# Cross attention of a two-layer trunk: inverse roots on VectorE instead of ScalarE, a new order on ScalarE, and norms' squares in PSUM

## The chip, the cores and the metric

The kernel runs on one core of one Trainium2 chip. The metric is the device time of one execution in microseconds (us). The core has five engines that each work through a queue of their own: TensorE (PE; its weight loads are listed as PEld), VectorE (DVE), ScalarE (ACT), GpSimd (POOL) and SyncE (SP), which here only issues DMAs. They hand work to each other through semaphores.

## What is computed

The reference is a decoder trunk of two layers on 512 positions of 1024 channels, in float32. The part that the change touches is the cross attention, with 4 heads of 128 channels and 256 memory positions, and the sums of squares of the norms:

```python
def _rms_norm(x, g):
    xf = x.astype(jnp.float32)
    y = xf * lax.rsqrt(jnp.mean(xf * xf, axis=-1, keepdims=True) + EPS)
    return (y * g.astype(jnp.float32)).astype(x.dtype)

def _memory_cross_attention(h, mem_n, wq, wkv, q_g, k_g, wo):
    ...
    q = _rms_norm((h @ wq).reshape(B, T, X_HEADS, X_HEAD_DIM), q_g)
    k, v = jnp.split(mem_n @ wkv, 2, axis=-1)
    ...
    s = jnp.einsum('bthd,bmhd->bhtm', q, k).astype(jnp.float32) / math.sqrt(X_HEAD_DIM)
    p = jax.nn.softmax(s, axis=-1)
    o = jnp.einsum('bhtm,bmhd->bthd', p.astype(v.dtype), v)
    return o.reshape(B, T, X_HEADS * X_HEAD_DIM) @ wo

for l in range(DEPTH):
    h = h + 0.5 * _swiglu(_rms_norm(h, norm_ffn1[l]), ffn1_wi[l], ffn1_wo[l])
    ...
    h = h + _memory_cross_attention(_rms_norm(h, norm_xattn[l]), ...)
    h = h + 0.5 * _swiglu(_rms_norm(h, norm_ffn2[l]), ffn2_wi[l], ffn2_wo[l])
```

## The kernel before

**Units.** Every large product is made of units: one unit is 128 output channels for all 512 positions, in one of the four PSUM banks of `pg`. A weight tile of 128 x 1024 is loaded into `raw` by SP, rounded to a short float `wH` by ScalarE (`split`, run ahead of its use by three units through `ahead`), and the rest `wL` is formed by GpSimd (L656). The activations are held in the same two parts. TensorE then does three matmuls for each of 8 slices (L707, L710, L713): 24 matmuls of 512 columns to a unit. PE works through the units in a fixed order written out by hand, and smaller pieces of work are put between the matmuls of a unit: `every(3, piece)` calls `piece(p)` after every third matmul, with p counting from 0, so p = 2 comes after 9 matmuls.

**Norms.** `norm` on ScalarE and VectorE adds the residual into `xT` (L1776 or, after the cross attention, L2356), splits it with its gain (L1262, L1744), squares each of the 8 slices on ScalarE (`square`, L1300) into one of the two halves of `sq` in SBUF, and sums the squares on VectorE into `sacc` (first L1752, a copy, then seven adds, L1754). `sq_used` and `sq_done` couple the two engines. After the last add VectorE drains and raises `stat_in` (L1732). A matmul with ones (`stat`, L749) then sums over the partitions. For the feed-forward part behind the cross attention (statistic 15) this matmul stands inside the second unit, after its 14th matmul (L796). Its root is taken on ScalarE (L1325) and its reciprocal on VectorE (L1737).

**Cross attention.** The query units U_XQ to U_XQ+3, one to a head, are followed by `by_token` (L734), 48 matmuls that make the values of the memory. For each head h, in this order:
- `x_query` (VectorE, L2292) copies the query out of `pg` and `x_square` (ScalarE, L1636) squares it into `sq`.
- `x_norms` (PE) sums the squares by position into 4 columns of bank `pT`. For head 0 it first does the same for the sum of squares of the residual (L1123), which waits for `stat_in`. The sums for the heads are L1127.
- `x_mean` (VectorE, L2298 to L2302) makes the variance, 128 x 4 numbers, in SBUF. `x_root` (ScalarE, L1640) takes its root.
- `x_scores` (PE, L1139) makes the scores in bank pair `pS`, once the exponentials of the head before have left it (`x_exp`). `x_max` (VectorE, L2309) takes their maxima, then the reciprocal of the root (L2313) and their product (L2315).
- `x_exps` (ScalarE, L1647) makes four exponentials of 128 x 256 with their sums. `x_weigh` (VectorE, L2321, L2325) divides by the sums.
- `x_turned` (PE, L829 on `prob`) transposes the result in two halves through `pT`; each is copied out by `x_turned_out` (ScalarE, L1262, `big<-pA`) before `pT` can be written again (`xst_out` counts this).

PE puts this beside units: in query unit j, the norms of head j-1 at p = 2, its scores at p = 3, the halves of head j-2 at p = 4 and 6. Beside the values: norms and scores of head 3 at p = 2 and 3, the halves of head 2 at p = 5 and 8, the first half of head 3 at p = 13, and its second half after all 48 matmuls. Then come the products with the values (L1162) and the output units (L1223 to L1225).

The order on ScalarE is written by hand (L1669 to L1704): the roots, exponentials, squares, copies of halves and the `ahead` splits of later weights stand in one queue, so whatever stands behind a waiting instruction waits too. All the places where ScalarE needs Sqrt after Exp or Exp after Sqrt load a table first (ACT_TABLE_LOAD).

## Time and profile before

| | us |
|---|---|
| median of 3 runs | 2668.67 (2668.64 to 2677.4) |
| the profiled execution, its own time | 2668.24 |
| its span in the trace | 2666.5 |
| PE busy in the span | 2626.6 (99%) |
| VectorE, ScalarE, GpSimd busy | 1142.3, 1089.0, 1231.0 |

The span runs from the first to the last instruction of the trace; 1.7 us of the execution lie around it. The two layers take about half each; the cross attention of layer 0 lies at 897 to 963 us, that of layer 1 at 2218 to 2284 us. A view named in the text is either a part of the profile's page or an answer drawn from the trace: the waits (who waited for whom), the timeline (instructions in order of time, with the idle time of the engine in front of them in brackets), or the list of one line's instructions.

### The profile page before, as it was taken

How to read it: one execution, taken by the hardware profiler on the slowest of the kernel's cores; microseconds unless marked ns; L12 is line 12 of the kernel's file. 1: busy time of each engine (PE TensorE's matmuls, PEld its weight loads, DVE VectorE, ACT ScalarE, POOL GpSimd, SP SyncE). 2: the span in 40 equal slices, each digit the busy share in tenths (PEclk: the TensorE clock that was granted, in tenths of full speed). 3: DMA queues.
4: the chain of work that ended last, by engine and by line, in shares of the span. 5: the costliest groups of instructions: out<-in, count | busy, mean ns of one | idle time of the engine just before them, and what ended most of it. 6: DMA issues, size and time to landing. Idle time of an engine off the chain costs nothing.

```text
span 2666.5 us, 35749 instructions
## 1 busy us (share of the span) xinstructions
PE 2626.6 (99%) x12597; PEld 2105.8 (79%) x12597; DVE 1142.3 (43%) x1813; ACT 1089.0 (41%) x1674; POOL 1231.0 (46%) x616
## 2 busy tenths in 40 slices
PE   8999999999999999999999999999999999999999
PEld 7888888866778778888888888887667787788887
DVE  3221258966535542121331212698664364421212
ACT  5322242367644554222342222424675445532222
POOL 4444456772234344444444444577522353444443
PEclk9999999999999999999999999999999999999999
DMA  4334334321233223333333343333212332333332
GB/s 136 103 95 119 99 95 111 76 60 51 59 87 113 81 79 111 95 95 98 92 103 95 95 123 93 105 103 72 60 50 58 99 107 79 87 103 95 97 100 79
DMA packets 474694, 243.75 MB, mean 91 GB/s; under 512 B 41052, under 2 KB 466886, under 8 KB 474566
## 3 DMA queue, kind: packets, MB, share of 16 engines
q1 hardware_dynamic: 474542, 242.04, 32.3%
q8 instruction: 80, 1.31, 0.2%
q14 instruction: 48, 0.39, 0.0%
q10 hardware_dynamic: 24, 0.01, 0.0%
HBM read 237.79 MB, written 2.10 MB: 90 GB/s over the span
## 4 chain that ended last, share of the span: by engine, by line
PE 63%; issue 17%; POOL 9%; DVE 4%; POOLq 3%; ACT 3%; DVEq 1%; DMA 1%; ACTq 0%; SPq 0%
PE pg L707 19%; PE pg L710 18%; PE pg L713 18%; POOL wL L656 9%; PE pA L1004 1%; POOLq L683 1%; PE pA L829 1%; PE pA L951 1%; POOLq L685 1%; PE pg L734 1%; DVE convb L1894 1%; ACT wH L1262 1%; PE pg L1225 1%; PE pg L1223 1%; PE pg L1224 1%
## 5 line engine op out<-in xcount | busy, mean ns | idle before, releaser
L656 POOL TENSOR_TENSOR wL<-raw,wH 128x1024 fp32r<-128x1024 f32 (+1 forms) x472 | 1088.7, 2308 | 1402.0 <-ACT wH L1262 1398.4
L1262 ACT ACTIVATE wH<-raw 128x1024 fp32r<-128x1024 f32 (+1 forms) x472 | 477.3, 1012 | 1128.5 <-PE pg L713 959.9
L707 PE MATMUL pg<-gxH,wH 128*128 128x512 f32 (+1 forms) x2288 | 896.0, 392 | 1.8 <-DVE big L1961 0.8
L713 PE MATMUL pg<-gxH,wL 128*128 128x512 f32 (+1 forms) x2288 | 892.2, 390 | 0.0
L710 PE MATMUL pg<-gxL,wH 128*128 128x512 f32 (+1 forms) x2288 | 887.3, 388 | 0.0
L707 PEld LDWEIGHTS pg<-gxH,wH 128*128 128x128 f32 x2288 | 429.9, 188 | 101.8 <-issue 14.7
L713 PEld LDWEIGHTS pg<-gxH,wL 128*128 128x128 f32 x2288 | 429.9, 188 | 89.6 <-issue 4.4
L710 PEld LDWEIGHTS pg<-gxL,wH 128*128 128x128 f32 x2288 | 430.0, 188 | 87.2 <-issue 3.5
L713 PE MATMUL pg<-hH,wL 128*128 128x512 f32 x1008 | 398.3, 395 | 0.0
L707 PE MATMUL pg<-hH,wH 128*128 128x512 f32 x1008 | 398.1, 395 | 0.0
L710 PE MATMUL pg<-hL,wH 128*128 128x512 f32 x1008 | 396.0, 393 | 0.0
L1776 DVE SCALAR_TENSOR_TENSOR xT<-pg,xT 128x512 f32<-128x512 f32 x112 | 77.3, 691 | 374.9 <-PE pg L713 374.7
L710 PEld LDWEIGHTS pg<-hL,wH 128*128 128x128 f32 x1008 | 189.2, 188 | 50.8 <-issue 12.5
L707 PEld LDWEIGHTS pg<-hH,wH 128*128 128x128 f32 x1008 | 189.5, 188 | 38.3 <-issue 2.3
L713 PEld LDWEIGHTS pg<-hH,wL 128*128 128x128 f32 x1008 | 189.4, 188 | 36.1
L1786 DVE TENSOR_TENSOR tb<-pg,rstd 128x512 f32<-128x512 f32 x88 | 60.8, 691 | 235.5 <-PE pg L713 234.7
L1791 DVE TENSOR_TENSOR pA<-pg,tmp 128x512 f32<-128x512 f32 x88 | 61.6, 700 | 224.4 <-PE pg L713 222.0
L1894 DVE SCALAR_TENSOR_TENSOR pA<-convb,par,pA 128x512 f32<-128x512 f32 x158 | 114.3, 752 | 7.4 <-issue 0.8
L1788 DVE TENSOR_TENSOR tmp<-pA,rstd 128x512 f32<-128x512 f32 x88 | 60.9, 692 | 125.1 <-ACT pA L1336 125.1
L1795 DVE TENSOR_TENSOR hL<-pA,hH 128x512 f32 x88 | 60.9, 692 | 90.8 <-ACT hH L1262 90.8
L1262 ACT ACTIVATE sq<-pA 128x512 f32<-128x512 f32 (+1 forms) x112 | 59.1, 528 | 99.2 <-PE pA L829 69.3
L684 POOL TENSOR_TENSOR convb<-convb,wsn 128x512 f32<-128x512 f32 x60 | 85.0, 1416 | 9.1 <-issue 0.4
(270 smaller groups left out, 2219.7 us busy)
## 6 DMA issues: line engine op xcount, KB each, us to landing
raw<-in_ffn_wi SPq DMA_DIRECT2D x352, 256.0 KB, 3.1
raw<-in_w_in SPq DMA_DIRECT2D x200, 256.0 KB, 3.2
raw<-in_ffn_wo SPq DMA_DIRECT2D x128, 256.0 KB, 3.0
raw<-in_ffn_wo SPq DMA_DIRECT2D x64, 192.0 KB, 2.6
raw<-in_xkv SPq DMA_DIRECT2D x32, 256.0 KB, 3.0
raw<-in_w_out SPq DMA_DIRECT2D x32, 256.0 KB, 3.0
raw<-in_sgu_out SPq DMA_DIRECT2D x32, 128.0 KB, 2.3
raw<-in_conv_out SPq DMA_DIRECT2D x32, 128.0 KB, 2.2
```

Of the source, the lines that this page charges most:

```text
L656: pool.tensor_tensor(wL[:, s % 4, 0:n, :], raw[:, s % 2, 0:n, :], wH[:, s % 4, 0:n, :].bitcast(F32), ALU.subtract)\
L684: pool.tensor_tensor(o, o, term, ALU.add)
L707: mm(o, wH[:, s, k, :], rh(k), start=(k == 0), stop=False)
L710: mm(o, wH[:, s, k, :], rl(k), start=False, stop=False)
L713: last = mm(o, wL[:, s, k, :], rh(k), start=False, stop=(k == kt - 1))
L1262: return act.activation(o, i, ACT.Copy, **kw)
L1776: STT(xT[:, k, :], bank, by, xT[:, k, :], ALU.mult, ALU.add).then_inc(evac, 1)
L1786: TTt(tb[:, 0, :], bank, rstd[:, :], ALU.mult).then_inc(evac, 1)
L1788: TTt(sr, ffn_sil, rstd[:, :], ALU.mult)
L1791: TTt(ffn_hid, bank, sr, ALU.mult).then_inc(evac, 1)
L1795: TTt(hL[:, slot, :].rearrange(flat), ffn_hid, hH[:, slot, :].rearrange(flat).bitcast(F32), ALU.subtract).then_inc(hid_l, 1)
L1894: STT(to, cin[:, j, k:k + T], w, o, ALU.mult, ALU.add)
```

## The change

1. `x_root`, its semaphore and the reciprocal L2313 go. `x_mean` makes the inverse root on VectorE: a first value from the bits of the variance (half of them subtracted from a constant, as integers), and two rounds of refinement. One operation and a wait become ten operations with a drain between them, on 128 x 4 numbers. Each of them has one operand in PSUM (`x_var`, `x_sqr`, slices of bank `pO`). The maxima go to PSUM too (`x_neg`).
2. The squares of `norm` go to two PSUM banks (`sqp`) instead of `sq`.
3. On ScalarE the exponentials of a head come before the second copy and the square of the next ones, and two `ahead` splits change place.
4. On PE the pieces beside query units 2 and 3 come one p later (norms 3, scores 4, halves 5 and 7). Those beside unit 1 and beside the values stay.
5. The matmul of statistic 15 comes after the 18th matmul of its unit instead of the 14th.

```diff
-        xnm = sb("xnm", [P, 4, TT])
+        xq2 = sb("xq2", [P, 4, TT])
...
+        x_var, x_sqr, x_neg = [pO[:, 16 * i:16 * i + 16].rearrange("p (h c) -> p h c", h=4)
+                               for i in range(3)]
...
+        sqp = (pA[:, 1, :], pA[:, 3, :])
...
-                                 between=within(14, lambda: stat(l, s_norm, ones))
+                                 between=within(18, lambda: stat(l, s_norm, ones))
...
                 def beside_queries(j, p):
                     if j >= 1:
-                        if p == 2:
+                        if p == (2 if j == 1 else 3):
                             x_norms(j - 1)
-                        if p == 3:
+                        if p == (3 if j == 1 else 4):
                             x_scores(j - 1)
                     if j >= 2:
-                        if p == 4:
+                        if p == 5:
                             x_turned(j - 2, 0)
-                        if p == 6:
+                        if p == 7:
                             x_turned(j - 2, 1)
...
-                    act.activation(sq[:, k % 2, :], xT[:, k, :], ACT.Square).then_inc(sq_done, 1)
+                    act.activation(sqp[k % 2], xT[:, k, :], ACT.Square).then_inc(sq_done, 1)
...
-                def x_root(h):
-                    act.wait_ge(xst_out, risen(xst_out, l, XSTEP["z", h] + 1))
-                    act.activation(xsc[:, h, :], xsc[:, h, :], ACT.Sqrt).then_inc(x_rt, 1)
...
                 x_square(0)
                 ahead(l, U_XQ + 1)
-                x_root(0)
                 x_exps(0)
                 x_square(1)
                 ahead(l, U_XQ + 2)
-                x_root(1)
                 x_turned_out(0, 0)
+                x_exps(1)
                 x_turned_out(0, 1)
                 x_square(2)
-                x_exps(1)
                 ahead(l, U_XQ + 3)
-                x_root(2)
                 x_turned_out(1, 0)
+                x_exps(2)
                 x_turned_out(1, 1)
                 x_square(3)
-                x_exps(2)
                 ahead(l, U_XV)
-                x_root(3)
+                ahead(l, U_XV + 1)
                 x_turned_out(2, 0)
-                ahead(l, U_XV + 1)
                 x_exps(3)
                 x_turned_out(2, 1)
                 ahead(l, U_XV + 2)
-                ahead(l, U_XV + 3)
                 x_turned_out(3, 0)
                 x_rows(0)
                 x_rows(1)
                 x_turned_out(3, 1)
+                ahead(l, U_XV + 3)
                 x_high(0)
...
-                        dve.tensor_copy(sacc[:, :], sq[:, 0, :]).then_inc(sq_used, 1)
+                        dve.tensor_copy(sacc[:, :], sqp[0]).then_inc(sq_used, 1)
                     else:
-                        TTt(sacc[:, :], sacc[:, :], sq[:, k % 2, :], ALU.add).then_inc(sq_used, 1)
+                        TTt(sacc[:, :], sacc[:, :], sqp[k % 2], ALU.add).then_inc(sq_used, 1)
...
                     if h == 0:
-                        TS(xvar[:, :], pT[:, 0:4], 1.0 / D, EPS, ALU.mult, ALU.add)
+                        TS(xvar[:, :], pT[:, 0:4], EPS / D, EPS * EPS, ALU.mult, ALU.add)
                         dve.drain()
-                        TS(xvar[:, :], xvar[:, :], EPS, None, ALU.mult)
-                        dve.drain()
-                    STT(xsc[:, h, :], pT[:, 4:8], 1.0 / XDH, xvar[:, :], ALU.mult, ALU.add)\
+                    v, r, y = x_var[:, h, :], x_sqr[:, h, :], xsc[:, h, :]
+                    STT(v, pT[:, 4:8], 1.0 / XDH, xvar[:, :], ALU.mult, ALU.add)\
                         .then_inc(xst_out, 1)
+                    dve.drain()
+                    TS(y.bitcast(I32), v.bitcast(I32), -0.5, 1597463007.0, ALU.mult, ALU.add)
+                    dve.drain()
+                    TTt(r, v, y, ALU.mult)
+                    dve.drain()
+                    TTt(r, r, y, ALU.mult)
+                    dve.drain()
+                    TS(xq2[:, h, :], r, -10.0 / 3, None, ALU.add)
+                    dve.drain()
+                    TTt(r, r, xq2[:, h, :], ALU.mult)
+                    dve.drain()
+                    STT(y, r, 5.0, y, ALU.add, ALU.mult)
+                    dve.drain()
+                    TTt(r, v, y, ALU.mult)
+                    dve.drain()
+                    STT(r, r, -0.5 * 27 / 512, y, ALU.mult, ALU.mult)
+                    dve.drain()
+                    STT(y, r, 1.5 * 3 / 8, y, ALU.add, ALU.mult)
...
-                        dve.tensor_reduce(xnm[:, h, 2 * half:2 * half + 2],
+                        dve.tensor_reduce(x_neg[:, h, 2 * half:2 * half + 2],
                                           pS[:, half, :].rearrange("p (c m) -> p c m", c=2),
                                           AX_X, ALU.max, negate=True)
-                    dve.wait_ge(x_rt, risen(x_rt, l, h + 1))
-                    dve.reciprocal(xsc[:, h, :], xsc[:, h, :])
                     dve.drain()
-                    TTt(xb[:, h, :], xnm[:, h, :], xsc[:, h, :], ALU.mult).then_inc(x_b, 1)
+                    TTt(xb[:, h, :], x_neg[:, h, :], xsc[:, h, :], ALU.mult).then_inc(x_b, 1)
```

## Rows read from the trace of the kernel before

**Rows 1.** The page, its first line and part 1: busy time of TensorE.
```profile
span 2666.5 us, 35749 instructions
...
PE 2626.6 (99%) x12597; PEld 2105.8 (79%) x12597; DVE 1142.3 (43%) x1813; ACT 1089.0 (41%) x1674; POOL 1231.0 (46%) x616
```

**Rows 2.** The waits of PE: for whom, us in total, times, longest.
```profile
PE pA L829 <- ACT prob L1262: 6.3, 4, 2.4
...
PE pA L1139 <- ACTq L1650: 5.6, 4, 1.4
...
PE pA L749 <- DVEq L1732: 1.9, 2, 1.0
...
PE pA L829 <- ACT big L1262: 1.0, 2, 0.5
PE pA L1123 <- DVEq L1732: 0.9, 2, 0.5
PE pA L1127 <- ACT sq L1636: 0.8, 2, 0.4
```

**Rows 3.** Timeline of PE, layer 0: start us, us, engine line op [idle before].
```profile
909.56 0.39 PE L710 MATMUL pg<-hL,wH 128*128 128x512 f32 x1
909.79 0.39 PE L713 MATMUL pg<-hH,wL 128*128 128x512 f32 x1
910.23 1.02 PE L1127 MATMUL pA<-ones,sq 128*128 128x1 f32 x8
...
911.89 1.89 PE L1139 MATMUL pA<-kT,qT 128*128 128x256 f32 x8
914.31 0.60 PE L829 MATMUL pA<-ident,prob 128*128 128x128 f32 x4
...
919.36 0.95 PE L1127 MATMUL pA<-ones,sq 128*128 128x1 f32 x8
...
930.09 0.95 PE L1127 MATMUL pA<-ones,sq 128*128 128x1 f32 x8
...
936.47 0.60 PE L829 MATMUL pA<-ident,prob 128*128 128x128 f32 x4
...
943.85 0.63 PE L829 MATMUL pA<-ident,prob 128*128 128x128 f32 x4 [0.81 <-DVE prob L2325]
```

**Rows 4.** Timeline of ACT, layer 0: a square, copies of halves, exponentials, a split.
```profile
909.45 0.63 ACT L1636 ACTIVATE sq<-qT 128x512 f32<-128x512 f32 x1
...
914.95 0.60 ACT L1262 ACTIVATE big<-pA 128x512 f32<-128x512 f32 x1 [2.40 <-PE pA L829]
...
939.96 0.56 ACT L1647 ACTIVATE prob<-pA,xb,xsc 128x256 f32<-128x256 f32 x1
...
942.36 0.60 ACT L1262 ACTIVATE big<-pA 128x512 f32<-128x512 f32 x1
942.85 1.05 ACT L1262 ACTIVATE wH<-raw 128x1024 fp32r<-128x1024 f32 x1
```

**Rows 5.** Timeline of DVE, layer 0.
```profile
897.53 2.71 DVE L1754 TENSOR_TENSOR sacc<-sacc,sq 128x512 f32<-128x512 f32 x1
...
902.87 0.16 DVE L2298 TENSOR_SCALAR xvar<-pA 128x4 f32<-128x4 f32 x1 [1.80 <-PE pA L1127]
903.11 2.04 DVE L2300 TENSOR_SCALAR xvar<-xvar 128x4 f32<-128x4 f32 x1
...
913.82 1.29 DVE L2309 TENSOR_REDUCE xnm<-pA 128x2 f32<-128x512 f32 x2 [2.37 <-PE pA L1139]
...
967.81 0.68 DVE L2356 TENSOR_TENSOR xT<-pg,xT 128x512 f32<-128x512 f32 x1
...
979.14 0.41 DVE L1752 COPY sacc<-sq 128x512 f32<-128x512 f32 x1
```

**Rows 6.** Timeline of POOL, layer 0: two of its operations (x2 is two together).
```profile
902.75 2.38 POOL L656 TENSOR_TENSOR wL<-raw,wH 128x1024 fp32r<-128x1024 f32 x1 [3.06 <-ACT wH L1262]
...
964.93 5.21 POOL L656 TENSOR_TENSOR wL<-raw,wH 128x1024 fp32r<-128x1024 f32 x2 [10.33 <-ACT wH L1262]
```

**Rows 7.** The instructions of line 2315: ns least/median/most, first and last start us.
```profile
L2315 DVE TENSOR_TENSOR xb<-xnm,xsc x8: 161/164/164, 906.9 to 2257.9; 128x4 f32<-128x4 f32 x8
```

More of the change, by code:

```diff
@@ L7 @@
 F32R = mybir.dt.float32r
+I32 = mybir.dt.int32
 BF16 = mybir.dt.bfloat16
@@ L348, in trunk @@
         xst_out = sig("xst_out", len(XSTEP))
-        x_rt = sig("x_rt", 4)
         x_b = sig("x_b", 4)
```

## The prediction

> **What bounds the kernel now.** The page comes first: TensorE is busy for 2626.6 of 2666.5 us [rows 1], so a change that takes no matmul away can win only idle time of PE, some 40 us in all. The waits of PE come next, because they say how much of that idle time belongs to the lines that the change touches: the scores behind the exponentials, 4 times up to 1.4; the two halves of the last head, the second of them 0.5; the sums in front of the first norms, 0.5 and 0.4; the matmul of statistic 15, 1.0 [rows 2]. All of them come twice or four times, so the layers are alike, and one layer can stand for both.
>
> The timeline of PE gives their true size. In the stream a matmul is listed with 0.39 but starts 0.23 behind the last one [rows 3], so an idle time in front of a matmul hides another 0.16 of lost start time. For one layer the lost starts are: scores of heads 2 and 3, 1.40 + 0.16 each, 3.12; first half of head 3, 0.81 + 0.16 = 0.97 [rows 3]; its second half, 0.52 + 0.16 = 0.68; statistic 15, 0.95 + 0.16 = 1.11; the residual's sums, 0.47 + 0.16 = 0.63, the last three from half of each total [rows 2]; head 0's sums, 0.4 and about 0.1, since these small matmuls overlap less, 0.5; head 1's sums, which start 0.44 behind a matmul instead of 0.23, 0.21 [rows 3]. Together 7.2 us a layer, **14.4 us in all: the most that the change can win**, whatever it saves on ScalarE.
>
> **The change, part by part.** I follow a head from T, the start of its L1127 on PE.
>
> *Roots on VectorE.* Today one small operation, then a wait for ScalarE's table load and root. After: ten operations. A small operation with a drain behind it takes 0.24 from start to start (902.87 to 903.11) [rows 5], so the chain takes 2.4 to 2.5. It starts when L1127 has ended, at T + 1.05, and ends at T + 3.5. Beside it PE makes the scores: they start at T + 1.66 (910.23 to 911.89) and the maxima start 1.93 behind them (913.82), at T + 3.59 [rows 3, 5]. The chain is hidden behind the scores with 0.1 to spare, and the bias is ready 1.29 + 0.24 later, at T + 5.1. No row has a small operation that writes PSUM. Its bounds are 0.24 (the row above, which reads PSUM) and 0.77 (0.68 for a full 128x512 operation [rows 5] plus a drain of about 0.08, 0.24 less 0.16). I take 0.27, near the small row since size, not place, sets these durations. That makes the chain 0.3 longer, the bias 0.2 later, and costs 0.3 where its cover is used up (below).
>
> On this point the Trainium skill speaks against the change: "VectorE: DVE Perf Modes", section on the TRN2 errata, gives a VectorE operation 120 fixed cycles from PSUM against 58 from SBUF. The rows do not bear it out at this size: 0.16 from PSUM (L2298) and 0.164 from SBUF (L2315) [rows 5, 7]. By the page's figure the ten steps would take 0.65 more (an estimate), and the sum would be about 2658 instead of 2656.
>
> *No wait for GpSimd.* Today an add of two SBUF operands at 897.53 takes 2.71 instead of 0.69, and a 128x4 operation at 903.11 takes 2.04 and ends with GpSimd's subtraction (902.75 + 2.38) [rows 5, 6]. An add of a PSUM and an SBUF operand in the middle of two such subtractions, at 967.81, takes 0.68 [rows 5, 6]. So with squares in PSUM the sum for the residual is complete 2 us sooner, the query copy behind it too, and both waits in front of head 0 (1.13) go; PE is the limit there.
>
> *Order on ScalarE.* The exponentials of head 1 or 2 now stand right behind a first half. The half is transposed 2.42 behind the scores, at T + 4.08 (911.89 to 914.31), the copy starts 0.64 later (914.95) and holds the queue for 0.49 [rows 3, 4]: exponentials at T + 5.2, about when the bias is ready. They take 2.40 (939.96 to 942.36), the second copy 0.49, the next square 0.63 [rows 4]: the square is ready at T + 8.73. PE wants it, one full unit later, at T + 9.13 (910.23 to 919.36) [rows 3]: covered by 0.4 for head 2, thanks to the p that moved. Head 1's square has no half in front of it but one more step of VectorE, and is covered by 0.5 in the same way, so its 0.21 goes. Beside the values p did not move, so head 3's sums come three matmuls sooner: 930.09 - 919.36 less today's 1.56 less 0.68 is T + 8.5 [rows 3]. **A new wait of 0.3**, to which the 0.3 of slower steps adds. The scores, which wait for the exponentials, come later than that and wait no more: 3.12 gone. Behind the moved second copy only PE's next norms wait for the bank; they come 1 us after it.
>
> Head 3: its exponentials stand behind the copy of head 2's first half. That is transposed at T + 4.82 (930.09 to 936.47 less 1.56); the copy makes it T + 5.95, the exponentials T + 8.35, and the half can be transposed 1.49 later (942.36 to 943.85), at T + 9.85. PE reaches it at T + 11.2 (943.85 - 930.09 less 1.56 less 0.97) [rows 3, 4]: covered by 1.4, so 0.97 goes, and 0.68 with it.
>
> *Splits.* The one moved forward issues no DMA itself; it lets GpSimd, and then SP's load for the tile two units on, go sooner. The one moved back feeds the second half of the output units, over 10 us later. I cost both at nothing: PE's output units cover the second, and the loads lie ahead of them.
>
> *Statistic 15.* The matmul comes 4 x 0.23 = 0.91 later in a place that is 1.11 late today. But the first copy, 0.41 from SBUF, will take about 0.69 from PSUM (0.68 for the add) [rows 5], 0.28 more; the seven adds keep their 0.69. Bounds of the wait that is left: 0.1 and 0.5; I take 0.35. The root behind it comes 1 us later relative to the units, and is wanted only when the fifth unit needs a bank, over two units on.
>
> **Sum for a layer:** 7.2 less 0.3 (head 3's sums) less 0.3 (slower steps) less 0.35 (statistic) is 6.25; 12.5 for two. The profiled execution took 2668.24, and 2668.24 - 12.5 = 2655.7; the median is 0.4 above it, so I predict **2656.1**, 0.47% less than 2668.67. A measurement of this kernel can tell about 0.5% from no change, 13.3 us: 2655.3 is the border, just below my number.
>
> **Rivals.**
> - *All of it comes back.* The steps take 0.24, statistic 15 waits no more: 14.4 less 2 x 0.3, 2654.9; the waits of the attention before it, 6.3 in four with the longest 2.4 [rows 2], may move by 1.5 either way, as low as 2653. For: the slack in each step is worked out above. Against: three slacks are under 0.4.
> - *GpSimd still blocks.* If the new operations do wait for GpSimd, nothing is won: its subtraction follows the split, and the split follows the same square that starts the sums, so in each head the chain would start under it and be held some 2 us, as at 903.11 [rows 5, 6]. Two of those 2 us a head reach PE for heads 1 to 3 (less 0.4 for two of them), 5, and head 0 keeps its 1.1: time about 2668, no change. Against it stands 967.81.
> - *Slower: steps as dear as large operations.* With a step s the chain is 10 s, e = 10 s - 2.5 too long. PE waits e - 0.5, e - 0.4 and e longer in heads 1, 2 and 3, and from e = 2.2 on e - 2.2 for the transposed half. Against 6.5 us won a layer this breaks even at s = 0.49 and is 0.5% slower from s = 0.66. At the upper bound of 0.77, e is 5.2: 4.7 + 4.8 + 5.2 + 3.0 = 17.7 a layer, 11.2 lost net, 2691. Only full 128x512 operations last that long in the rows [rows 5].
> - *Steps somewhat slow:* s = 0.35 gives e = 1.0 and 0.5 + 0.6 + 1.0 = 2.1 a layer instead of the 0.3 taken, 2660.
>
> **Chances.** My forecast (2655 to 2657.5) 0.58; all of it comes back 0.18; somewhat slow steps 0.15; GpSimd still blocks 0.06; dear steps 0.03. The border cuts the forecast's case at 0.8 below its middle: about a third of it, and nearly all of the second case, lie beyond: 0.36 faster; 0.03 slower; 0.61 within. The range, 2653 to 2661, takes in the first three cases, whose outer edges leave some 0.15 out.
>
> **What the profile would show.** Right: no ACT_TABLE_LOAD between heads; L1139 and the transposes of head 3 with no idle in front; about 0.3 to 0.6 in front of the fourth L1127; the new steps 0.24 to 0.3 apart, whatever GpSimd does; the adds of squares at 0.69 throughout. Wrong: steps over 0.35 apart, a wait of VectorE that ends with GpSimd's subtraction, or a new wait at head 1's or 2's sums.

## The result and the profile after

| | before | after | ratio (95% interval) |
|---|---|---|---|
| first comparison, median (least to most), us | 2668.75 (2668.64 to 2677.4) | 2653.85 (2650.45 to 2654.91) | 0.9926 (0.9913 to 0.9938) |
| second comparison, a later one | 2671.99 (2666.77 to 2676.85) | 2651.93 (2651.12 to 2657.01) | 0.9927 (0.9912 to 0.9941) |
| profiled execution of the first, its own time and span | 2668.24, 2666.5 | 2653.85, 2652.1 | |

The changed kernel is faster by 0.74%. The forecast of 2656.1 lay 2.2 us above the median and its range held it, but the outcome it called likeliest, "within 0.5% of before", did not come. The change won more than the 13.3 us of the border, and the prediction had put its sum 0.8 us short of that border. Two executions of other kernels (3907.72 us with the squares back in SBUF, 6772.49 us with the places one later) were disturbed runs and are left out of the medians below.

The lines of the changed kernel are shifted: L707, L710, L713 are now L710, L713, L716; L749 is L752, L829 is L832, L1127 is L1130, L1139 is L1142, L1636 is L1639.

First the page's head and busy times, for [rows 1]:

```profile
span 2652.1 us, 35861 instructions
...
PE 2624.7 (99%) x12597; PEld 2107.5 (79%) x12597; DVE 1125.9 (42%) x1875; ACT 1072.1 (40%) x1654; POOL 1228.7 (46%) x616
```

The span is 14.4 us shorter with the same 12597 matmuls. VectorE is busy for less time although it has 62 instructions more.

The waits of PE, for [rows 2] (for whom, us in total, times, longest):

```profile
PE pA L832 <- ACT prob L1265: 5.9, 4, 2.4
...
PE pA L1130 <- ACT sq L1639: 0.5, 2, 0.3
PE pA L752 <- DVEq L1727: 0.3, 1, 0.3
```

The scores, the residual's sums and both halves of the last head are gone from the list (the line of L832 that is left has its four waits outside the cross attention). The sums of the heads keep two waits of 0.3, one a layer, and statistic 15 one. Where they stand is seen in the timeline of PE, layer 0, for [rows 3] (start us, us, engine line op, idle before):

```profile
910.21 0.95 PE L1130 MATMUL pA<-ones,sq 128*128 128x1 f32 x8
...
919.27 0.95 PE L1130 MATMUL pA<-ones,sq 128*128 128x1 f32 x8
...
920.87 1.89 PE L1142 MATMUL pA<-kT,qT 128*128 128x256 f32 x8
...
928.07 1.02 PE L1130 MATMUL pA<-ones,sq 128*128 128x1 f32 x8 [0.26 <-ACT sq L1639]
...
929.74 1.89 PE L1142 MATMUL pA<-kT,qT 128*128 128x256 f32 x8
...
939.27 0.60 PE L832 MATMUL pA<-ident,prob 128*128 128x128 f32 x4
941.10 0.60 PE L832 MATMUL pA<-ident,prob 128*128 128x128 f32 x4
```

The one wait of the layer stands in front of the fourth sums, where the prediction had put it: 0.26 idle, and 0.66 from start to start instead of 0.23. The two lines of L1142 are the scores of heads 2 and 3, the last two lines the halves of head 3: no idle time. Before, the scores of head 2 stood like this, and those of head 3 with the same 1.40:

```profile
922.52 1.99 PE L1139 MATMUL pA<-kT,qT 128*128 128x256 f32 x8 [1.40 <-ACTq L1650]
```

The timeline of VectorE with the new steps of head 1 and, after the dots, the sums of statistic 15, for [rows 5]:

```profile
911.20 0.17 DVE L2296 SCALAR_TENSOR_TENSOR pA<-pA,xvar 128x4 f32<-128x4 f32 x1 [0.93 <-PE pA L1130]
911.46 0.16 DVE L2299 TENSOR_SCALAR xsc<-pA 128x4 int32<-128x4 int32 x1
911.70 0.17 DVE L2301 TENSOR_TENSOR pA<-pA,xsc 128x4 f32<-128x4 f32 x1
...
913.40 0.16 DVE L2315 SCALAR_TENSOR_TENSOR xsc<-pA,xsc 128x4 f32<-128x4 f32 x1
913.73 1.30 DVE L2321 TENSOR_REDUCE pA<-pA 128x2 f32<-128x512 f32 x2 [0.17 <-PE pA L1142]
...
973.68 0.68 DVE L1747 COPY sacc<-pA 128x512 f32<-128x512 f32 x1
974.45 5.36 DVE L1749 TENSOR_TENSOR sacc<-sacc,pA 128x512 f32<-128x512 f32 x7
```

GpSimd's timeline in the same stretch, for [rows 6]:

```profile
910.57 2.37 POOL L659 TENSOR_TENSOR wL<-raw,wH 128x1024 fp32r<-128x1024 f32 x1 [6.67 <-ACT wH L1265]
```

From 911.20 to 913.40 the nine starts behind the first are 2.20 apart in all, 0.244 a step, and all of that lies inside GpSimd's subtraction (910.57 to 912.94) or just behind it: no step waits for GpSimd. The chain ends at 913.56, and the maxima still wait 0.17 for PE, so it is hidden. In head 0 the operation that was held for 2.04 at 903.11 [rows 5] is gone: the diff folds its factor into L2298.

Where the time came from is read by setting the same matmul of both traces side by side. The number of matmuls is the same, so each has a partner:

| the same matmul, its start (us) | before | after | after less before |
|---|---|---|---|
| before the first mixing unit (near 381) | 380.98 | 381.16 | +0.18 |
| first of that unit | 381.89 | 381.39 | -0.50 |
| before a stall of the other attention (near 570) | 570.11 | 568.07 | -2.03 |
| behind that stall | 575.99 | 576.77 | +0.78 |
| before the residual's sums, layer 0 | 899.48 | 900.29 | +0.81 |
| behind statistic 15, layer 0 | 987.61 | 981.11 | -6.50 |
| before the residual's sums, layer 1 | 2220.64 | 2213.20 | -7.43 |
| behind statistic 15, layer 1 | 2310.11 | 2295.69 | -14.42 |

The cross attention itself won 7.3 us in layer 0 and 7.0 in layer 1, 14.3 in all, against 6.25 each forecast. Outside it, some 2 us were won before 570, mostly near 381 and 462, in places that the prediction had not priced; 2.8 were given back near 570, and 0.9 was won between the two attentions. In this execution these nearly cancel. In the second profile of the changed kernel (span 2649.4) the attention won 7.3 and 7.0 again, but only 1.4 was given back near 570.

The two kernels differ there as follows. Windows of the kernel before (stretch, us, busy time of PE, PEld, DVE, ACT, POOL with instructions, granted clock of TensorE, DMA share, GB/s):

```profile
570.00:574.00 4.00, 3.01 (x15) 1.61 (x15) 3.41 (x6) 3.23 (x7) 3.54 (x4) 1.00 0.07 22
```

and of the changed kernel:

```profile
570.00:574.00 4.00, 3.16 (x10) 1.75 (x10) 2.74 (x3) 2.64 (x6) 3.55 (x3) 0.57 0.23 68
```

with the instruction in its timeline of PE that stands at its start:

```profile
570.84 1.08 PE L832 MATMUL pA<-ident,prob 128*128 128x128 f32 x4 [2.37 <-ACT prob L1265]
```

PE had been idle for 2.37 (0.99 before), the granted clock fell from 1.00 to a mean of 0.57, that is 1.2 GHz for most of the stretch, and four transposes took 1.08 instead of the 0.63 that they take there in the second profile. The second profile has the same 2.4 us wait and no fall, and is 1.4 us quicker there (7.28 from matmul to matmul instead of 8.69). That is the price of this fall. The longer wait itself comes and goes and cannot be put down to the change: two of the kernels below run the same instructions as the changed one up to the cross attention, and take 5.91 (old order, no roots) and 5.88 (query places of before) there, like the 5.89 of before.

### The profile page after: what moved, and what is told of

Its sections match the earlier page's. It is cut to its first block, busy times and chain, and to the rows that moved or that the text cites. A ratio compares the mean times of both kernels' runs of the same rounds, so it can differ in the third digit from the quotient of the medians.

```text
span 2652.1 us, 35861 instructions
## 1 busy us (share of the span) xinstructions
PE 2624.7 (99%) x12597; PEld 2107.5 (79%) x12597; DVE 1125.9 (42%) x1875; ACT 1072.1 (40%) x1654; POOL 1228.7 (46%) x616
## 4 chain that ended last, share of the span: by engine, by line
PE 93%; DVE 3%; ACT 2%; issue 1%; DVEq 0%; ACTq 0%; DMA 0%; SPq 0%; POOLq 0%
PE pg L710 27%; PE pg L713 27%; PE pg L716 27%; PE pg L737 2%; PE pA L832 2%; PE pA L1007 1%; PE pA L954 1%; DVE convb L1889 1%; PE pg L1228 1%; PE pg L1226 1%; PE pg L1227 1%; PE pA L752 1%; PE pA L1142 1%; PE pA L1165 1%; ACT prob L1265 0%
## 5 line engine op out<-in xcount | busy, mean ns | idle before, releaser
L710 PE MATMUL pg<-gxH,wH 128*128 128x512 f32 (+1 forms) x2288 | 896.5, 392 | 0.3 <-DVE gxL L1825 0.3
L716 PE MATMUL pg<-gxH,wL 128*128 128x512 f32 (+1 forms) x2288 | 891.5, 390 | 0.0
L713 PE MATMUL pg<-gxL,wH 128*128 128x512 f32 (+1 forms) x2288 | 887.3, 388 | 0.0
L710 PEld LDWEIGHTS pg<-gxH,wH 128*128 128x128 f32 x2288 | 430.1, 188 | 99.1 <-issue 14.7
L716 PEld LDWEIGHTS pg<-gxH,wL 128*128 128x128 f32 x2288 | 429.9, 188 | 89.1 <-issue 3.9
L713 PEld LDWEIGHTS pg<-gxL,wH 128*128 128x128 f32 x2288 | 430.0, 188 | 87.9 <-issue 4.0
L716 PE MATMUL pg<-hH,wL 128*128 128x512 f32 x1008 | 398.6, 395 | 0.0
L710 PE MATMUL pg<-hH,wH 128*128 128x512 f32 x1008 | 398.2, 395 | 0.0
L713 PE MATMUL pg<-hL,wH 128*128 128x512 f32 x1008 | 396.0, 393 | 0.0
L713 PEld LDWEIGHTS pg<-hL,wH 128*128 128x128 f32 x1008 | 189.2, 188 | 51.5 <-issue 12.9
L710 PEld LDWEIGHTS pg<-hH,wH 128*128 128x128 f32 x1008 | 189.7, 188 | 38.3 <-issue 2.1
L716 PEld LDWEIGHTS pg<-hH,wL 128*128 128x128 f32 x1008 | 189.5, 188 | 35.9
```

The costliest lines, as they stand in the source:

```text
L710: mm(o, wH[:, s, k, :], rh(k), start=(k == 0), stop=False)
L713: mm(o, wH[:, s, k, :], rl(k), start=False, stop=False)
L716: last = mm(o, wL[:, s, k, :], rh(k), start=False, stop=(k == kt - 1))
```

## The experiments

The lengths in this table are read off each profile as above: from the last matmul before the residual's sums to the one that in the changed kernel is the first full one behind statistic 15, the same by count in every kernel. (With the places one later the statistic stands behind that matmul, so there the difference to after is taken four matmuls further on.) They lie within one execution, so the rest of the program does not blur them. But falls of the clock inside the attention are in them: one in layer 1 with the squares back in SBUF, one in each layer with only the squares in PSUM and with the temporaries in SBUF, one and two with ten more steps, none in the other profiles. Medians of the second and fourth comparison come from one chip, those of the third from another.

| kernel | comparison | median, us | ratio (95% interval) | attention layer 0, 1 (us) |
|---|---|---|---|---|
| before | all | 2668.75 to 2673.1 | | 88.13, 89.47 |
| after | first | 2653.85 | 0.9926 (0.9913 to 0.9938) | 80.81, 82.49 |
| after, again | second | 2651.93 | 0.9927 (0.9912 to 0.9941) | 80.79, 82.51 |
| squares back in SBUF | third | 2657.59 | 0.9941 (0.9919 to 0.9962) | 81.90, 85.26 |
| only squares in PSUM | third | 2668.91 | 0.9981 (0.9971 to 0.9991) | 88.73, 90.13 |
| temporaries in SBUF | third | 2660.36 | 0.9956 (0.9942 to 0.9970) | 85.53, 87.60 |
| ten more steps | third | 2670.18 | 0.9991 (0.9978 to 1.0004) | 87.21, 90.49 |
| old order, no roots | second | 2655.16 | 0.9935 (0.9920 to 0.9950) | 82.17, 83.90 |
| roots on ScalarE | second | 2660.06 | 0.9954 (0.9936 to 0.9972) | 83.51, 85.29 |
| places one later | second | 2652.53 | 0.9922 (0.9907 to 0.9937) | 0.7 and 0.9 below after |
| query places of before | fourth | 2652.28 | 0.9926 (0.9914 to 0.9938) | 80.54, 82.57 |
| statistic 15 at the 14th | fourth | 2654.64 | 0.9933 (0.9921 to 0.9945) | 81.70, 83.45 |

The changed kernel was repeated in the second comparison:

> The changed kernel once more, on the same chip as the next three and beside runs of the kernel before. Theory A: what the prediction missed is partly TensorE's clock, which falls to 1.2 GHz for some us after long waits of PE, more often in the kernel before, which has eight more waits of 0.8 to 1.6: the fastest run of each differs by 16 to 18 us, the medians by more wherever the kernel before loses its clock. Theory B: clock falls come at the same rate in both; medians and fastest runs differ alike, by 15.

### Squares of the norms back in SBUF, and squares in PSUM alone

The first kernel is the changed one with this part undone; the second is the kernel before with this part alone.

```diff
-                    act.activation(sqp[k % 2], xT[:, k, :], ACT.Square).then_inc(sq_done, 1)
+                    act.activation(sq[:, k % 2, :], xT[:, k, :], ACT.Square).then_inc(sq_done, 1)
...
-                        dve.tensor_copy(sacc[:, :], sqp[0]).then_inc(sq_used, 1)
+                        dve.tensor_copy(sacc[:, :], sq[:, 0, :]).then_inc(sq_used, 1)
...
-                        TTt(sacc[:, :], sacc[:, :], sqp[k % 2], ALU.add).then_inc(sq_used, 1)
+                        TTt(sacc[:, :], sacc[:, :], sq[:, k % 2, :], ALU.add).then_inc(sq_used, 1)
```

(The second kernel has the same lines the other way round, in the kernel before.)

> The kernel after the change, with the norms' squares back in SBUF. Theory A (the adds of squares no longer wait for GpSimd, and that is worth time in three places): adds of 2.7 us come back; the two gaps of PE at the start of layer 0's mixing part come back (0.68 in front of its first unit's last slice near 381 us, 0.93 near 462 us); PE waits 0.6 + 0.5 in front of head 0's sums in each layer; the statistic's first copy is 0.28 shorter. Together 1.6 + 2.2, less 0.3 to 0.6: 2656.5 to 2657.5 against 2653.9. Theory B (the two gaps near 381 and 462 went by a chance of DMA and of the order of VectorE and GpSimd): only head 0's waits come back, 2655.5 to 2656.

> The kernel before the change, with nothing changed but the norms' squares, which go to PSUM. Theory A: no add over 0.7 us, the gaps near 381 and 462 us go (1.6), head 0's waits go (1.1 a layer), the statistic waits 0.28 longer a layer, the waits of the scores stay at 1.4: 2668.7 - 1.6 - 2.2 + 0.6 = 2665.5. Theory B: the gap near 381 us stays, 2667.

Waits of PE with the squares back in SBUF:

```profile
PE pA L1130 <- ACT sq L1639: 1.3, 4, 0.4
PE pA L1126 <- DVEq L1727: 0.9, 2, 0.5
...
PE pg L710 <- DVE big L1956: 0.8, 1, 0.8
...
PE pg L710 <- DVE gxL L1739: 0.5, 1, 0.5
```

The residual's sums wait 0.5 twice again, as in [rows 2], and head 0's own 0.4. So the attention of layer 0 is 1.1 longer, as both theories have it; the 2.8 of layer 1 have a fall of the clock in them, at 2219. But there is also a wait of the first mixing unit for `gxL`, which the prediction had not on its list. The groups of VectorE's instructions show how large the matter is. The norms' adds and copies in the kernel before (count, busy us, mean ns of one, idle before):

```profile
L1754 DVE TENSOR_TENSOR sacc<-sacc,sq 128x512 f32<-128x512 f32 x49 | 50.1, 1022 | 5.2 <-issue 0.9
L1752 DVE COPY sacc<-sq 128x512 f32<-128x512 f32 x7 | 13.9, 1988 | 0.0
```

and in the changed kernel:

```profile
L1749 DVE TENSOR_TENSOR sacc<-sacc,pA 128x512 f32<-128x512 f32 x49 | 33.7, 688 | 4.9 <-issue 0.4
L1747 DVE COPY sacc<-pA 128x512 f32<-128x512 f32 x7 | 4.8, 682 | 0.0
```

VectorE is busy 25.5 us less in seven norms, since none of the adds and copies is held as the add at 897.53 [rows 5] any more: the adds now take 686 to 690 ns, all 49. Before, 8 adds and 5 copies were held. In the first norm of the mixing part they reach PE. Timeline of ScalarE in the kernel before:

```profile
376.60 0.64 ACT L1300 ACTIVATE sq<-xT 128x512 f32<-128x512 f32 x1 [2.46 <-DVE sacc L1754]
377.74 1.07 ACT L1262 ACTIVATE wH<-raw 128x1024 fp32r<-128x1024 f32 x1 [0.51 <-DMA raw<-in_w_in]
```

and of VectorE and PE there:

```profile
373.85 2.71 DVE L1754 TENSOR_TENSOR sacc<-sacc,sq 128x512 f32<-128x512 f32 x1
...
379.44 2.39 DVE L1744 SCALAR_TENSOR_TENSOR gxL<-xT,par,gxH 128x512 fp32r<-128x512 f32 x1 [0.82 <-ACT gxH L1262]
...
381.89 0.50 PE L707 MATMUL pg<-gxH,wH 128*128 128x512 f32 x1 [0.52 <-DVE gxL L1744]
```

The add held for 2.71 keeps its half of `sq`, the next square waits 2.46 for it, the splits behind the square come later in ScalarE's queue, and the last `gxL` reaches PE 0.68 late (0.91 from start to start instead of 0.23). The two kernels agree on the cause: 0.90 with the squares in SBUF, 0.23 in both kernels with the squares in PSUM. The other gap that the change closed in layer 0, 1.16 near 462 us, is not the squares' doing: it is closed in layer 0 of both of these kernels (the 0.8 for `big` above lies in layer 1), and 1.14 again with the query places of before, although that kernel differs from the changed one only further on, in the cross attention. It comes and goes with how VectorE and GpSimd happen to meet there: the last operation on `big` (L1961, L1956 in the changed kernel) took 3.06 us in the kernel before and 3.08 with the query places of before, ending with PE's wait, but 1.98 in the changed kernel.

Alone, this part brings next to nothing (0.19%; I had expected 2665.5 or 2667). The waits before head 0 go, but statistic 15 now waits longer; waits of PE with the squares in PSUM alone:

```profile
PE pA L750 <- DVEq L1733: 2.4, 2, 1.2
```

1.2 instead of 1.0 at statistic 15, because the first copy is 0.28 longer out of PSUM, as forecast; and in this profile the granted clock falls in three places, two of them inside the attention, which is why its lengths in the table are no shorter.

The move to PSUM did not free VectorE altogether. `gxL` has two operands in SBUF in both kernels (L1744, L1739 after), and 13 of its 56 operations were held before, 14 are after, up to 2.39 where the others take 0.74.

### The new steps' temporaries in SBUF

```diff
-        x_var, x_sqr, x_neg = [pO[:, 16 * i:16 * i + 16].rearrange("p (h c) -> p h c", h=4)
-                               for i in range(3)]
+        x_var, x_sqr, x_neg = [sb(f"xs{i}", [P, 4, TT]) for i in range(3)]
```

> The kernel after the change, with the variance, the product and the maxima in SBUF instead of PSUM. Theory (an operation of VectorE with all its operands in SBUF waits for GpSimd's running subtraction; one with an operand in PSUM does not): each head's chain of ten starts under a subtraction and is held until it ends, 1.5 to 2.2 us a head, PE waits in front of the sums of heads 1 to 3, 2 x (1.1 + 1.5 + 1.8), less what is covered: 2660 to 2664. Rival (place does not matter for so small an operation): steps stay 0.24 apart, 2654.

Timeline of VectorE, head 1 of layer 0:

```profile
908.99 0.16 DVE L2295 SCALAR_TENSOR_TENSOR xs<-pA,xvar 128x4 f32<-128x4 f32 x1 [0.49 <-PE pA L1129]
909.25 1.95 DVE L2298 TENSOR_SCALAR xsc<-xs 128x4 int32<-128x4 int32 x1
911.27 0.16 DVE L2300 TENSOR_TENSOR xs<-xs,xsc 128x4 f32<-128x4 f32 x1
```

and of GpSimd:

```profile
908.81 2.36 POOL L658 TENSOR_TENSOR wL<-raw,wH 128x1024 fp32r<-128x1024 f32 x1 [7.46 <-ACT wH L1264]
```

The first step still reads PSUM and takes 0.16 inside GpSimd's subtraction. The second has its operands in SBUF alone, takes 1.95 and ends at 911.20, 0.03 behind the subtraction (908.81 + 2.36 = 911.17). From then on GpSimd is idle and the steps that the timeline lists next are 0.24 apart, as with temporaries in PSUM. At head 3 two subtractions follow each other and hold two steps, the second for 1.96 and the third, a product of two SBUF operands, for 2.25. So place alone does not set the price of a step here: what costs is being held while GpSimd's subtraction runs, and a step with an operand in PSUM is not held. The Trainium skill, "SBUF — State Buffer", section "Who interferes with whom", says the same in its own terms: VectorE blocks against GpSimd with two SBUF inputs, or in a mode that takes the port pair which both share, and does not with at most one SBUF input outside such a mode. The runs fit that: 2.25 for the product with two SBUF inputs, 0.16 to 0.17 for every step with one input in PSUM. For the integer step with one SBUF input, 1.95, they fit only if it ran in such a mode, which no run here shows.

The attention became 4.7 and 5.1 us longer. Against the changed kernel the starts that waited (sums of heads 1 and 2, first half of head 3) explain 2.9 and 3.2 of that; each layer has a fall of the clock as well (behind waits of 1.03 and 1.02), and what is left, 1.8 and 1.9, is put down to it. The median of 2660.36 lies in the range expected (2660 to 2664). Three of the five executions had a mean granted clock of 1.000 and took 2660.07 to 2660.36, hardly less than the profiled one with its two falls; what they lost instead, no profile shows. This is the rival "GpSimd still blocks" run on the chip; by its waits it cost 2.9 to 3.2 a layer of the 7 won, where the rival had put 5 for heads 1 to 3.

### Ten more steps

```diff
                     STT(y, r, 1.5 * 3 / 8, y, ALU.add, ALU.mult)
+                    for _ in range(10):
+                        dve.drain()
+                        TTt(x_idle[:, h, :], v, xvar[:, :], ALU.mult)
```

> The kernel after the change, with ten more operations of 128x4 behind each head's chain (with a drain each; their result is not used). By the predicted slacks (0.5, 0.4 and none for heads 1, 2 and 3, 2.2 for the last transposed half) 2.44 us more of chain cost 1.9 + 2.0 + 2.4 + 0.2 = 6.5 a layer: 2667. Rival (the chain lies beside the scores and ScalarE's queue with more room than that): under 2660.

Waits of PE, and a stretch of the windows:

```profile
PE pA L1130 <- ACT sq L1639: 9.3, 6, 2.4
```

```profile
925.00:930.00 5.00, 5.00 (x19) 4.00 (x18) 3.72 (x20) 0.17 (x1) 1.69 (x1) 0.66 0.35 105
```

The attention became 6.4 and 8.0 longer. By the prediction's rule for dear steps the extra 2.45 a head would cost 2.45 - 0.5, 2.45 - 0.4 and 2.45 in heads 1 to 3, 6.45 a layer (and 0.25 for the transposed half). The waits themselves came out smaller: from start to start 2.13, 2.42 and 1.14 in layer 0, so 5.0 lost, and 5.3 in layer 1. What is left goes with the clock: the window above stands behind a wait of 2.04, PE is busy throughout, and its granted clock is 0.66. There are three such falls in the attention of this profile, one in layer 0 and two in layer 1. Against the changed kernel the attention grew by 14.4 us in both layers, of which the waits explain 9.4 (10.3 less the 0.9 that the changed kernel waits itself); the other 5.0 is put down to the falls, some 1.7 each. I had expected 2667, the rival under 2660; ten steps more give the whole gain back.

### ScalarE's order of before, without the roots; and the roots on ScalarE, with the new order

The first kernel is the changed one with `x_exps` and two `ahead` splits where they stood before:

```diff
                 x_turned_out(0, 0)
-                x_exps(1)
                 x_turned_out(0, 1)
                 x_square(2)
+                x_exps(1)
                 ahead(l, U_XQ + 3)
```

and likewise for heads 2 and 3. The second is the changed one with `x_root` back on ScalarE behind the `ahead` split of each head, and the reciprocal on VectorE:

```diff
                 ahead(l, U_XQ + 1)
+                x_root(0)
                 x_exps(0)
```

> The kernel after the change with ScalarE's order of before (exponentials behind second copies and squares, the two splits at their old places), still without roots. Theory A (the roots and their table loads were what made the exponentials late; with them gone and PE's places one later the order does not matter): squares of heads 2 and 3 are ready sooner, so the wait of 0.43 in front of head 3's sums goes too, and the scores still do not wait: same as after, to 1 us faster. Theory B (the order is what lets the scores go without a wait): 1.0 to 1.6 us of wait in front of the scores of heads 2 and 3 in each layer, 4 to 6 us slower than after.

> The kernel after the change with the roots on ScalarE as before (two table loads to a head, a reciprocal on VectorE), everything else of the change kept. Theory A: Exp's table is loaded behind the first half's copy, so the exponentials of heads 1 and 2 come 1.28 later; PE waits 0.9 in front of head 2's sums and 1.6 instead of 0.43 in front of head 3's: 2 us a layer, 4 us slower than after. Theory B (order and places alone remove the waits): same as after.

With the old order, the sums of the heads no longer wait at all, and the second half of head 3 waits for a copy; timeline of PE:

```profile
940.32 0.66 PE L832 MATMUL pA<-ident,prob 128*128 128x128 f32 x4 [1.54 <-ACT big L1265]
```

It costs 1.38 and 1.39 us a layer against the second profile of the changed kernel, 3.2 us by the medians. Neither theory foresaw that wait: the first is right that scores and sums do not wait, and wrong that the order does not matter. So most of the attention's gain (5.6 to 6.0 of 7.0 to 7.3 a layer) was there with VectorE's roots, PSUM, the places and the later statistic, and the new order adds 1.4.

With the roots on ScalarE the new order has a price that the old one had not. Its timeline, head 1:

```profile
911.70 1.28 ACT L1644 ACT_TABLE_LOAD   x1
913.00 0.20 ACT L1644 ACTIVATE xsc<-xsc 128x4 f32<-128x4 f32 x1
...
916.60 1.28 ACT L1651 ACT_TABLE_LOAD   x1
...
920.78 0.62 ACT L1640 ACTIVATE sq<-qT 128x512 f32<-128x512 f32 x1
```

and on PE:

```profile
921.55 1.02 PE L1131 MATMUL pA<-ones,sq 128*128 128x1 f32 x8 [1.00 <-ACT sq L1640]
...
931.84 1.02 PE L1131 MATMUL pA<-ones,sq 128*128 128x1 f32 x8 [1.68 <-ACT sq L1640]
```

The load of 1.28 for the exponentials stands ahead of the square that PE's next sums need, so the sums of heads 2 and 3 start 1.39 and 2.08 behind the matmul before them: 3.0 lost a layer instead of 0.43. The attention is 2.7 and 2.8 longer, 5.5 in all, where I had expected 4. By the medians the whole execution is 8 longer, and the profiled one 8.8: it also has the two gaps outside the attention that come and go (near 462, and near 570 with a fall of the clock), 2.5 in all, and a wait of PE at the start of the program that is 1.1 longer.

The scores do not wait in this kernel either. So with the new order the roots themselves are worth 2.7 of the 7 us a layer, and the rest of the change removes the waits of the scores without them. The old order with the roots and the rest of the change was not run, so the 7 us cannot be divided among the parts once for all.

### Places on PE, and statistic 15

Head 3's sums and scores beside the values one place later, with statistic 15 behind the 20th matmul; then the query places of before; then statistic 15 behind the 14th matmul:

```diff
-                    if p == 2:
-                        x_norms(3)
                     if p == 3:
+                        x_norms(3)
+                    if p == 4:
                         x_scores(3)
```

```diff
-                        if p == (2 if j == 1 else 3):
+                        if p == 2:
                             x_norms(j - 1)
-                        if p == (3 if j == 1 else 4):
+                        if p == 3:
                             x_scores(j - 1)
```

```diff
-                                 between=within(18, lambda: stat(l, s_norm, ones))
+                                 between=within(14, lambda: stat(l, s_norm, ones))
```

> The kernel after the change with the sums and scores of head 3 one place later beside the values (p = 3 and 4) and the statistic behind the 20th matmul instead of the 18th. Theory: the waits of 0.43 in front of head 3's sums and of 0.43 in front of the statistic in layer 1 go, and nothing new comes: 1.3 us faster than after, which only the trace can tell from clock falls. Rival: the last half is late by the shift and PE waits there, same as after.

> The changed kernel with the pieces beside query units 2 and 3 back in their old places (norms at p = 2, scores at 3, halves at 4 and 6). The prediction's step says that head 2's square and head 1's are ready in time only thanks to the p that moved: by the slacks of the changed kernel's trace (square of head 1 ends at 909.54, its sums start at 910.21; square of head 2 ends at 918.86, its sums start at 919.27) and sums 0.68 sooner, head 1's sums would start about 0.01 late and head 2's 0.27 late, head 3's 0.26 as now: 0.5 to 0.6 a layer lost in waits of the sums, time 0.3 to 0.6 above the changed kernel. Rival, which I now hold for likelier: everything that makes head 2's square (sums, scores, half and exponentials of head 1) moves forward by the same 0.68, so its slack of 0.4 stays, head 3's spacing grows from 21 matmuls to 24, and its wait of 0.26 goes too: no wait of the sums over 0.1 in either layer, time 0.4 to 0.9 below the changed kernel. The rows of the waits decide, the time can't.

> The changed kernel with the matmul of statistic 15 back behind the 14th matmul of its unit. It comes 0.91 sooner and meets the copy from PSUM, 0.28 longer. By the prediction's term it was late by 1.11 before and by 0.35 after: this kernel would wait 1.11 + 0.28 less what is hidden now, a start-to-start gap of 1.4 to 1.6 in front of it in each layer, as 1.57 in the kernel of before with squares in PSUM alone: 0.9 to 1.3 a layer lost, 1.8 to 2.6 in all, about 2654 against the 2651.9 to 2653.9 of the changed kernel. Rival: with the output units moved 6 us forward the second unit starts later relative to the norm, and the old place would be covered too: gap under 0.4, no change in the time.

One place later: neither L1130 nor L752 is left in PE's waits, and the attention is 0.7 and 0.9 shorter than after. The median (2652.53 beside 2651.93) cannot show that. The theory holds; against before, these lengths are 8.0 and 7.9 shorter, 15.9 in all.

With the query places of before, the timeline of PE, layer 0:

```profile
907.96 1.02 PE L1130 MATMUL pA<-ones,sq 128*128 128x1 f32 x8
...
917.10 0.95 PE L1130 MATMUL pA<-ones,sq 128*128 128x1 f32 x8
...
926.17 0.95 PE L1130 MATMUL pA<-ones,sq 128*128 128x1 f32 x8
```

and of ScalarE:

```profile
907.18 0.63 ACT L1639 ACTIVATE sq<-qT 128x512 f32<-128x512 f32 x1
916.07 0.62 ACT L1639 ACTIVATE sq<-qT 128x512 f32<-128x512 f32 x1
925.13 0.62 ACT L1639 ACTIVATE sq<-qT 128x512 f32<-128x512 f32 x1
```

The squares end 0.15, 0.41 and 0.42 before PE wants them: no wait in layer 0, not even at head 3. Layer 1 has one of 0.33 in front of head 1's sums. So the rival was right for heads 2 and 3: what makes the next square moves together with the sums, and it is the distance between one head's sums and the next head's that sets the slack. In the changed kernel that distance was cut by three matmuls between heads 2 and 3, and only there is a wait. Only head 1 has its slack from the new places (0.67 there, 0.15 here). In sum the moved places are worth nothing: with the old ones the attention is 0.25 shorter in layer 0 and 0.06 longer in layer 1, and the time (2652.28) is the same within the runs' spread.

Statistic 15 in its old place; timeline of PE, both layers:

```profile
982.35 1.12 PE L752 MATMUL pA<-sacc,ones 128*128 128x512 f32 x2 [0.82 <-DVEq L1727]
...
2296.51 1.12 PE L752 MATMUL pA<-sacc,ones 128*128 128x512 f32 x2 [1.19 <-DVEq L1727]
```

From start to start 1.21 and 1.57, so 0.98 and 1.34 lost; the changed kernel loses 0.08 in layer 0 and 0.43 in layer 1. The attention is 0.9 longer in each layer, what four matmuls take (4 x 0.23). The first expectation holds (0.9 to 1.3 a layer lost), though the gap of 1.21 in layer 0 is below the 1.4 to 1.6 that it gave.

## Why the prediction was right and wrong

**The mechanism held.** Each wait that it listed went, and the terms, read off the starts in the two timelines of PE, are these: scores of heads 2 and 3 3.12 (3.12 forecast), both halves of head 3 1.65 (1.65), the residual's sums 0.63 (0.63), head 0's sums 0.52 (0.5), head 1's 0.20 to 0.24 (0.21). The one new wait stands where it was put, in front of head 3's sums. The table loads between heads are gone: ScalarE's group of them at the exponentials and roots, 8 and 6 in the kernel before, is now this:

```profile
L1646 ACT ACT_TABLE_LOAD x2 | 2.6, 1283 | 0.0
```

**Step "roots on VectorE": the price was too high.** I took 0.27 for a step that writes PSUM; it is 0.24 to 0.26, so the chain is as long as with the row's 0.24. The new wait is 0.43 in all, where 0.3 and 0.3 had been set aside. The steps took 0.17 with PSUM operands, and 0.16 with SBUF ones once GpSimd was out of the way. The rule that the prediction weighed against the rows (a larger fixed cost of VectorE out of PSUM; the Trainium skill, "VectorE: DVE Perf Modes", section on the TRN2 errata) did not hold for this size. By that figure of the Trainium skill the ten steps would have been 0.65 longer (an estimate); they are 0.0 to 0.1 longer than the 2.4 of the row.

**Step "statistic 15": right on average, too low in layer 0.** Of 1.11 a layer, 0.76 was to come back; 1.03 came back in layer 0, where 0.08 is left, and 0.68 in layer 1. The difference between the layers stands in front of VectorE's first add: in layer 1 it comes 0.45 idle behind the copy, and what it waits for there the profile does not show. The price of the longer copy, 0.28, was right: the first copy took 0.68, and statistic 15 waited 0.23 longer with the squares in PSUM alone.

**The measure of a lost start was too low.** I counted the start that waited (idle time and 0.16). But the matmuls right behind it are slower too: the distances between the starts of a head's eight scores add up, over the four heads, to 6.25 before and 6.04 after, and the residual's sums, the transposes and the last matmuls behind them show 0.1 each in the same way, some 0.5 a layer.

So the step that failed is **the sum for a layer**: 6.25 was forecast and 7.3 and 7.0 were measured. Its mechanism was right; its terms were mis-sized, nearly all to one side. The dear step accounts for 0.17 of the difference (0.6 set aside, 0.43 lost), statistic 15 for 0.27 in layer 0 and -0.08 in layer 1, the matmuls behind the waits for 0.5; some 0.1 stays unexplained in each layer. That lifts the attention from 12.5 to 14.3 us, beyond the border of 13.3, without anything else. The prediction had called 14.4 "the most that the change can win"; by the same measure of lost starts it left out the 0.5 a layer, and with the places one later the attention won 15.9. Forecast and border lay 0.8 apart; so "faster" or "within" hung on terms of 0.2 to 0.5, and the chance of 0.36 for "faster" was all that the prediction gave to their being off.

**Step "no wait for GpSimd": it looked at one norm of seven.** It counted the norm before the cross attention (1.13 a layer, right) and left out the others, though the same adds and copies sum squares there. One of them kept PE waiting 0.68 near 381 us, and 0.28 at the same place of layer 1. The waits of PE for `gxL` and `big`, 0.5 and 0.8, stood in the same list as the lines of [rows 2]. The first of them went with the squares; the second goes and comes by itself.

**The sum was made against one execution whose granted clock stayed at 1.00 until its last microsecond.** In the second comparison the three fastest runs of before (2666.77 to 2668.93) had a mean granted clock of 1.000, and the slowest, up to 2676.85, of 0.996 to 0.998; of the changed kernel, four of six runs had 1.000 (2651.12 to 2652.39). At that clock, from median to median, the difference is 2667.45 less 2651.48, 16.0 us or 0.60%; by the medians of all runs it is 20.1, and the fastest runs differ by 15.7, a little under the 16 to 18 of the first theory. So in that comparison the gain also contains falls of the clock, which the changed kernel met more rarely. The prediction had no term for that. The profiles put such falls behind waits of PE. That the removed waits are what makes them rarer is likely (behind its start-up the kernel before has 12 waits over 0.9 us in its profile, the changed one 6; three falls stand in the attention with ten more steps, two with the squares in PSUM alone), but was not tried by itself.

**"Thanks to the p that moved"** was wrong for head 2: its slack of 0.4 is the same with the old places. The number was right and the reason was not.

**The rivals.** "All of it comes back" (2654.9, as low as 2653) is nearest to what happened. "GpSimd still blocks" appeared when the temporaries were in SBUF, at less than its price. "Dear steps" had the direction right: by its rule some 2.4 us more chain a head bring back the time of before, and ten more steps did. That the size came out is luck: their waits were smaller than the rule says, and falls of the clock, for which it had no term, made up the rest.

## What to carry to other kernels

Where a sum comes out beside the border between two outcomes, look at which side its choices lean to: here three small terms, off by 0.2 to 0.5 us a layer, hid a gain that the rows allowed. Apply an edit to every place that runs the edited line, not only to the one the change is named after: a group of equal instructions whose mean lies far above its least shows that an engine is held (49 adds at a mean of 1022 ns where the least takes 691, 16 us in all; 7 copies at 1988 where the least takes 413, 11 us). And in a chain that repeats from head to head, moving a consumer moves what it feeds: the slack comes from the distance between two repeats, not from the place of one.

## What was not expected of the hardware

A wait of PE of 1 to 2.4 us can be paid for again by the clock. The granted clock fell to 1.2 GHz at a wait of 2.37 in one profile and did not at the same wait in another; the fall cost 1.4 us. It also fell behind waits of 1.03 (temporaries in SBUF) and 1.41 (only squares in PSUM), while in the profile of the kernel before four waits of 1.40 to 1.42 passed without a fall; what decides, no run shows. With ten more steps, 9.4 us of waits went with an attention 14.4 us longer. An integer step of 128 x 4 numbers from SBUF to SBUF took 1.95 us beside GpSimd's subtraction, and 0.16 from PSUM beside such a subtraction.
